# Stick-breaking scores as three products of high and low parts, with VectorE dividing the turned queries and keys

**Profile.** The page is one execution under the profiler, slowest core; times in us unless marked ns, Lnnn a source line. Parts: engine busy times, 40 slices in busy tenths (PEclk is TensorE's granted clock), DMA queues, the critical chain, the costliest instruction groups (busy, mean ns, idle before and its releaser), DMA issues. The chain is left out here.

```text
span 2304.3 us, 36433 instructions
## 1 busy us (share of the span) xinstructions
PE 2137.6 (93%) x13337; PEld 1764.0 (77%) x13337; DVE 1382.9 (60%) x2408; ACT 762.0 (33%) x1430; POOL 165.5 (7%) x220
## 2 busy tenths in 40 slices
PE   6888999999998988998887989899999999999995
PEld 6735888888885555656566878899999999999994
DVE  6378787555684565674445444356565665756656
ACT  4173101112117886774334332222221212212122
POOL 0000000000004551001340000000000000000000
PEclk9999999999998999999998999999999999999997
DMA  4411222222223202634997340110111101111002
GB/s 163 126 39 63 87 83 106 105 82 84 85 67 95 61 10 74 191 130 172 369 392 251 137 146 1 50 56 28 55 41 41 55 27 55 33 48 55 27 22 91
DMA packets 179410, 218.92 MB, mean 95 GB/s; under 512 B 28828, under 2 KB 119324, under 8 KB 178140
## 3 DMA queue, kind: packets, MB, share of 16 engines
q1 hardware_dynamic: 164612, 187.69, 25.0%
q0 software_dynamic: 8320, 27.27, 3.1%
q10 hardware_dynamic: 6360, 2.38, 0.4%
HBM read 181.17 MB, written 36.13 MB: 94 GB/s over the span
## 5 line engine op out<-in xcount | busy, mean ns | idle before, releaser
L2703 DVE TENSOR_TENSOR x_all<-x_all,ff_down 128x512 f32<-128x512 f32 x396 | 269.7, 688 | 159.5 <-PE ff_down L2608 159.4
L558 PE MATMUL pr_acc<-pr_w_hi,h_hi 128*128 128x512 f32 x720 | 283.1, 393 | 8.0 <-PEq L838 8.0
L559 PE MATMUL pr_acc<-pr_w_lo,h_hi 128*128 128x512 f32 x720 | 283.0, 393 | 0.0
L560 PE MATMUL pr_acc<-pr_w_hi,h_lo 128*128 128x512 f32 x720 | 282.8, 393 | 0.0
L990 DVE TENSOR_SCALAR_CACHE_REDUCE bi_flags<-scores,bi_thr 128x384 bf16<-128x384 f32 (+6 forms) x231 | 215.9, 993 | 1.2
L2593 PE MATMUL ff_up<-m_hi,up_hi 128*128 128x368 f32 x528 | 175.4, 332 | 2.0 <-PEq L2391 2.0
L480 ACT ACTIVATE pr_staged<-pr_acc 128x512 f32<-128x512 f32 x72 | 43.2, 599 | 404.4 <-PE pr_acc L560 404.4
L2595 PE MATMUL ff_up<-m_hi,up_lo 128*128 128x368 f32 x528 | 174.8, 331 | 0.0
L2594 PE MATMUL ff_up<-m_lo,up_hi 128*128 128x368 f32 x528 | 174.7, 331 | 0.0
L2594 PE MATMUL ff_up<-m_lo,ff_up_hi 128*128 128x368 f32 x528 | 174.2, 330 | 0.0
L2593 PE MATMUL ff_up<-m_hi,ff_up_hi 128*128 128x368 f32 x528 | 173.6, 329 | 0.0
(11 more groups left out here) (282 smaller groups left out, 4208.9 us busy)
## 6 DMA issues: line engine op xcount, KB each, us to landing
out_proj<-pr_staged SPq DMA_DIRECT2D x90, 256.0 KB, 2.0
up_raw<-in_w_up SPq DMA_DIRECT2D x44, 512.0 KB, 5.0
w_raw<-in_w_in SPq DMA_DIRECT2D x10, 2048.0 KB, 8.3
sa_keys<-in_cache_k_a SPq DMA_DIRECT2D x64, 256.0 KB, 5.4
sa_keys<-in_cache_k_b SPq DMA_DIRECT2D x64, 256.0 KB, 6.9
sa_values<-in_cache_v_b POOLq DMA_DIRECT2D x56, 256.0 KB, 7.2
sa_values<-in_cache_v_a POOLq DMA_DIRECT2D x48, 256.0 KB, 6.7
ff_down_raw<-in_w_down SPq DMA_DIRECT2D x22, 512.0 KB, 3.4
```

What stands on the lines that cost most here:

```text
L558: pe.matmul(out, hi[:, c, at], w_hi[s][:, c, 0:width], start=c == 0, stop=False)
L559: pe.matmul(out, hi[:, c, at], w_lo[s][:, c, 0:width], start=False, stop=False)
L560: ins = pe.matmul(out, lo[:, c, at], w_hi[s][:, c, 0:width], start=False, stop=c == KC - 1)
L2703: dve.tensor_tensor(at, at, down[n][:], ALU.add).then_inc(down_added.sem, 1)
```

**Starting point.**

| what | value |
| --- | --- |
| time, median of 3 runs | 2306.14 us (2304.88 to 2307.22) |
| span of the profiled execution | 2304.3 us |
| mean granted TensorE clock | 0.972 of full speed |
| TensorE busy, whole span | 2137.6 us (93%) |
| VectorE busy, whole span | 1382.9 us (60%) |
| ScalarE busy, whole span | 762.0 us (33%) |
| stick-breaking stage, first to last score product | 703.9 to 863.8 us |

**Reference program.**

```python
def stick_breaking_attend(q, q_pos, k, v, k_pos):
    z = jnp.einsum('bqhd,blhd->bhql', q, k).astype(jnp.float32) * (HEAD_DIM ** -0.5)
    strict = (k_pos[None, :] < q_pos[:, None])[None, None]
    log_keep = jnp.where(strict, jax.nn.log_sigmoid(-z), 0.0)
    after = lax.cumsum(log_keep, axis=3, reverse=True) - log_keep
    log_a = jnp.where(strict, jax.nn.log_sigmoid(z) + after, -jnp.inf)
    return jnp.einsum('bhql,blhd->bqhd', jnp.exp(log_a).astype(v.dtype), v)
```

**Modification.** Queries and keys are held in fp32r as a high part and a low part (raw minus high). ScalarE still copies the turned rows to SBUF (`q_raw`, `k_raw`, in the memory of the low parts); VectorE then makes the high part by a copy and the low part by a subtraction in place. A score tile is three accumulated products, high by high, high by low and low by high, with the two heads taking turns inside each product. The wait ahead of a score now asks for the parts of its own query and key tiles (`LOW_MADE`), where before the first score of a pair waited for all five copies. The scan, the sigmoids and everything after them stay.

```diff
-    QK_WITH = {6: (0, 1), 7: (2, 3), 8: (4,)}
+    SPLITS = [(0, 1), (2, 3), (4,)]
+    QK_WITH = {6: SPLITS[0], 7: SPLITS[1], 8: SPLITS[2]}
+    LOW_MADE = [3, 4, 7, 8, 10]
...
-    q_t = [sb(f"q_t{b}", [P, ROWS]) for b in range(2)]
-    k_t = [sb(f"k_t{b}", [P, ROWS]) for b in range(2)]
+    q_hi, k_hi = ([sb(f"{n}{b}", [P, ROWS], F32R) for b in range(2)] for n in ("q_hi", "k_hi"))
+
+    def raw_then_low(name):
+        with nc.sbuf_tensor(f"st_{name}_raw", [P, ROWS], F32, align_bytes=64) as raw:
+            pass
+        return raw, sb(f"{name}_lo", [P, ROWS], F32R)
+    q_raw, q_lo = zip(*(raw_then_low(f"q{b}") for b in range(2)))
+    k_raw, k_lo = zip(*(raw_then_low(f"k{b}") for b in range(2)))
...
             def score(g, k):
                 i, t = divmod(g, NT)
                 r = tile_rows(t)
-                if t == 0 and k == 0:
-                    pe.wait_ge(taken, copies_of[i, len(QK) - 1] + 1)
+                two = scores_of[g][2 * k:2 * k + 2]
                 last = scores_of[g][-2][0]
-                for c, hh, a, w in scores_of[g][2 * k:2 * k + 2]:
-                    if hh == 0:
-                        pe.wait_ge(taken, c + 1 - NS + 1)
-                    ins = pe.matmul(banks[c % NS][:, 0:w], q_t[i % 2][half(hh), t * P:(t + 1) * P],
-                                    k_t[i % 2][half(hh), a:a + w], start=True, stop=True)
-                    if c < last:
-                        ins.then_inc(made, 1)
+                last_key = (two[0][2] + two[0][3] - 1) // P // 4
+                pe.wait_ge(qk_split, 2 * len(QK) * i + LOW_MADE[max([0, 2, 4][t // 4], [1, 3, 4][last_key])])
+                pe.wait_ge(taken, two[1][0] - NS + 1)
+                b = i % 2
+                for n, (q, key) in enumerate(((q_hi, k_hi), (q_hi, k_lo), (q_lo, k_hi))):
+                    for c, hh, a, w in two:
+                        ins = pe.matmul(banks[c % NS][:, 0:w], q[b][half(hh), t * P:(t + 1) * P],
+                                        key[b][half(hh), a:a + w], start=n == 0, stop=n == 2)
+                        if n == 2 and c < last:
+                            ins.then_inc(made, 1)
...
-                    ins = act.activation(q_t[i % 2][:, at], banks[c % NS][:, 0:n * P], ACT.Copy, scale=HD ** -0.5)
+                    ins = act.activation(q_raw[i % 2][:, at], banks[c % NS][:, 0:n * P], ACT.Copy, scale=HD ** -0.5)
...
-                    ins = act.activation(k_t[i % 2][:, at], banks[c % NS][:, from_k:from_k + n * P], ACT.Copy)
+                    ins = act.activation(k_raw[i % 2][:, at], banks[c % NS][:, from_k:from_k + n * P], ACT.Copy)
...
         @block.vector
         def _(dve):
+            def split_qk(i, bs):
+
+                def parts(b):
+                    what, t0, n = QK[b]
+                    at = slice(t0 * P, (t0 + n) * P)
+                    return [tuple(x[i % 2][:, at] for x in of) for name, *of in (("q", q_raw, q_hi, q_lo), ("k", k_raw, k_hi, k_lo))
+                            if what in (name, "both")]
+                for b in bs:
+                    dve.wait_ge(taken, copies_of[i, b] + 1)
+                    for raw, high, low in parts(b):
+                        ins = dve.tensor_copy(high, raw)
+                    ins.then_inc(qk_split, 1)
+                dve.wait_ge(qk_split, 2 * len(QK) * i + LOW_MADE[bs[-1]] - len(bs))
+                for b in bs:
+                    for raw, high, low in parts(b):
+                        ins = dve.tensor_tensor(low, raw, high.bitcast(F32), ALU.subtract)
+                    ins.then_inc(qk_split, 1)
+
+            for bs in SPLITS:
+                split_qk(0, bs)
             dve.memset(unread[:], 1.0).then_inc(unread_set, 1)
...
                     dve.tensor_tensor_scan(x[:, ::-1], x[:, ::-1], unread[0:r, :].to_broadcast([r, w]), 1.0,
                                            ALU.mult, ALU.bypass).then_inc(scanned, 1)
+                i, t = divmod(n, NT)
+                if t in QK_WITH and i + 1 < PAIRS:
+                    split_qk(i + 1, QK_WITH[t])
```

More of the change, by code:

```diff
@@ L1196, in stick @@
     stored = [sem(f"stored{b}") for b in range(2)]
+    qk_split = sem("qk_split")
     made, taken, scanned, weighed, turns, turns_out, used, o_out = (
```

**Forecast.** TensorE and ScalarE were taken to bound the stick-breaking stage together. Of 9 to 12 us of TensorE time saved, 5 to 6 return; VectorE's added work and the first score's wait cost little: about 5 us less, 2301 us, between 2294 and 2312.

**After the run.** Run time went down by 0.5%.

The changed kernel takes 2294.8 us (median of 7 runs, 2291.28 to 2302.09), the kernel before 2305.94 us (7 runs, 2304.7 to 2311.44): 11.1 us less, ratio 0.995 with a 95% interval of 0.9938 to 0.9961. It is faster by more than the forecast's 5 us, and 0.8 us inside the lower end of the range. The profiled executions span 2304.3 us before and 2291.8 us after.

The account below looks back on a forecast made before the run.

Parts of the forecast that it names:

- the forecast's 5 us: Whole kernel: the sum of all terms, about 5 us less, giving 2301 us.
- The first score waits for two divided blocks in place of five copies, about the same moment: Start of the stick-breaking stage: the new wait ends about when the old one did, so no time is counted.
- 9 to 12 us of TensorE time: Score products of the stick-breaking stage: 60 pairs of products save 0.15 to 0.25 us each on TensorE.
- the feared case: Score products: half-height fp32r products do not overlap, 18 us more over the stage, 2321 us; slower by over 0.2% had 0.16.
- The new size: A 512-wide pair of score tiles: three fp32r products take 3 x 0.24 + 0.16 = 0.88 us, 0.25 us less.
- About half should come back, 5 to 6 us: Stick-breaking stage: of the TensorE time saved, about half shortens the kernel, since ScalarE's own 141 us of work stays.
- about 5 us more for each pair of heads, 20 us in all: VectorE in the stick-breaking stage: the work added by the change, 20 us in all.
- has room for: VectorE in the stick-breaking stage: busy only 98.7 of 164.2 us, so it can take the added 20 us.
- about 1 us later: Start of the stick-breaking stage: VectorE's added work delays the first scan by about 1 us, only there.

**Why the prediction came true, and which steps of it did not.**

**The main cause of the outcome is the relaxed wait: alone it took 7.9 us off, and with it in place the cheaper products took off nothing more that can be measured.** Before, the first score of each pair of heads waited until ScalarE had copied all five blocks of the next queries and keys. The wait itself is short, 0.53 us at the second pair, but it comes right behind 1.25 us of idleness, and TensorE's granted clock then fell from 1.00 to 0.50 for 6.8 us. With this wait alone relaxed, and fp32 products and no divisions as before, the stage went from 186.0 to 178.8 us and the kernel from 2307.1 to 2299.2 us. In the one profile of each, three spells at half clock in the stage, 13.6 us in all, are gone with it. At half speed they can cost half their length, 6.8 of the stage's 7.2 us (an estimate). Two of them, 10.2 us, stand at new pairs; the third stands behind the last score, and other kernels with the new wait have one there.

**The products are not without effect, and the two savings do not add up.** With the old wait kept beside the cheaper products and the divisions, the kernel took 2301.6 us, 4.7 less than its kernel before, and the changed kernel on the same chip 2297.6; between these two the intervals overlap. So the wait is worth 7.9 us when it comes first, and some 4 by the medians, within the noise, when it comes last. The profiles suggest why. With the new wait and fp32 products, with or without the divisions, or four fp32r products, none of the three new pairs fell to the lower clock. The changed kernel fell at two of three in both of its profiles (3.4 and 3.4 us, then 6.8 and 3.4), and with the old wait put back at all three (6.8 us each). Over all runs the mean granted clock of the whole kernel was 0.971 before, 0.974 with the new wait alone, 0.971 and 0.972 in the changed kernel. So the changed kernel, unlike the one with the new wait alone, is not faster by a higher clock than before, but by less work and less waiting. That its clock ate up what the products saved fits these numbers, but no run shows it by itself.

**"The first score waits for two divided blocks in place of five copies, about the same moment": this step failed.** It put the relaxed wait at nothing. It holds for the start of the stage: 703.97 us before, 704.66 after, with the stage itself starting 0.8 us later. At the three later pairs the fifth copy comes late, and there the old wait stood on the path, 0.53 to 0.59 us each time. These 1.7 us are not its price either: in the kernel before, the second pair, with a fall of the clock, took 44.7 us, the third, with the same stall and no fall, 42.2, and with the new wait alone both took 41.7.

**"9 to 12 us of TensorE time": too large.** The score products' busy time fell by 6.2 us, from 56.4 to 50.2. The mechanism was right: the two heads' fp32r products run side by side, 0.24 to 0.33 us from one product to the next at 512 columns, and the feared case that they would not, and the kernel take 2321 us, did not come about. The 512-wide pair of score tiles saved 0.16 us (1.06 to 0.90 from its start to the next instruction), where 0.25 was forecast. The new size was forecast well (0.88 us); the old one was taken as the 1.13 us for which it is shown, but the next instruction begins after 1.06.

**"About half should come back, 5 to 6 us": the products brought less.** With the new waits and divisions but fp32 products the stage took 178.8 us and the kernel stood at 0.9952 of its kernel before; with the fp32r products the stage took 178.2 and 181.3 us in two profiles, and the kernel stood at 0.995 and 0.996. With the new wait in place no gain from the products can be measured in the whole; a steady pair at full clock gained 0.5 us at best. At the start of the second pair the cheaper products even go with a fall of the clock (0.72 from 737 to 743 us) that the kernel with fp32 products and the same waits doesn't show (1.00). Adding a fourth product (10.7 us of TensorE) cost 1.2 to 4.3 us in the stage and 3.4 to 5.9 us in the kernel's time; leaving two out (20 us) returned 2.3 to 5.4 us in the stage and nothing in the time, with the mean clock of the scores down to 0.85.

**VectorE "about 5 us more for each pair of heads, 20 us in all": it was 38.4 us.** The divisions take 23.0 us in copies and 17.5 in subtractions. For the first pair of heads, with no multiply of GpSimd beside them, they sum to 5.1 us, as forecast; for the others it is 11.8 us each. A copy of a 512-wide block takes 0.42 us alone, and 2.0 to 2.2 us when it begins beside a multiply of GpSimd (timeline, changed kernel):

```profile
734.97 0.40 DVE L1420 CAST st_q_hi<-st_q_raw 128x512 fp32r<-128x512 f32 x1
735.14 2.09 POOL L1261 TENSOR_TENSOR st_prob<-st_prob,st_rest 128x1023 f32<-128x1023 f32 x1 [0.18 <-DVE st_rest L1437]
735.29 2.22 DVE L1420 CAST st_k_hi<-st_k_raw 128x512 fp32r<-128x512 f32 x1
```

The second copy ends at 737.51 us, just behind the multiply (737.23). The Trainium skill ("SBUF — State Buffer", section "SBUF: two separate sides") says that a VectorE operation in a two-port mode, or with two inputs in SBUF, and a GpSimd operation that reads SBUF take a shared pair of ports as an exclusive lock, which the one that starts first keeps to its end. The trace agrees: the copy began inside the multiply and ended 0.28 us behind it. That VectorE "has room for" the work was right all the same: with fp32 products and the new waits the stage took 178.8 us with the divisions, and 178.8 without them. The first scan coming "about 1 us later" was right too: 7.25 us into the stage, and 6.34 before.

**What stays open.** Of the 12.5 us between the two profiles, 7.8 lie in the stage, and the rest in stages that were not changed. The largest part of the rest, 2.9 us, lies in the attention over the samples, which took 179.4 us in the only profile of the kernel before and 175.6 to 176.5 in all seven others, the one with only the new wait among them. The kernel before shows the DMA there at 371 and 374 GB/s in two windows of 20 us, where five other profiles show 385 to 389. The sparse attention differs too, by up to 8 us: 174.5 to 175.4 us in four profiles (the kernel before, the changed one twice, the old wait put back), and 178.6 to 182.6 in the other four, where TensorE waits 2.5 to 4.9 us for one transfer of values, in place of 1.7 or less. So the span of one profile doesn't price a change of this size; the stage and the medians do. Whether these differences go with the kernel, the chip or the one execution is open. So is why the kernel with the old wait put back was 4.7 us faster in its medians than the kernel before, while its one profile has the same stage of 186.0 us.

So the direction was forecast, and the time of 2294.8 us lies in the range, but by luck: it is 0.8 us from the end of it, and the larger part of the gain came from a wait that the forecast had put at nothing.

**What to carry to other kernels.**

A wait's price is not the idle time in its row: look at the granted clock and at the durations of the same instructions behind it. Where TensorE and another engine hand work to and fro, relax waits that ask for more than the next instruction reads, above all where a short stall follows another (here 7.9 us for a wait of 1.7). And where TensorE is not the only bound, cheaper products may leave it idle more often and lower its clock: check the clock of the stage before counting the saving.

**What the runs showed of the hardware that was not expected.**

- TensorE's granted clock fell to the lower level without any long pause, and not each time. In the 4.00 us ahead of the second pair's first score product TensorE had been busy 2.22 us in the kernel before, with idle gaps of 1.25 and 0.53 us, and the clock fell for 6.8 us. Ahead of the third pair it had been busy 2.16 us, with gaps of 1.25 and 0.59 us, and the clock stayed. In the changed kernel it had been busy 2.67 to 2.70 us ahead of the six new pairs of two profiles, and the clock fell at four of them. With the new wait alone, and with divisions and fp32 products, it had been busy 2.84 or 2.85 us ahead of all six new pairs, with one gap of 1.16 us at the second, and the clock stayed at 1.00.
- The price of one such spell: the same seven turns took 1.70 us in place of 0.94, 24 value products 2.83 in place of 1.53.
- fp32 costs little more than three fp32r products here: with the heads side by side, 1.06 against 0.90 us to the next instruction at 512 columns, and the weight loads rose from 240 to 360 in the trace.
